# Layer 0's projection begins with a key group, and the first loads go by order of use

### What is the reference?

```python
def diff_attention(h, w_qkv, q_g, k_g, lam, subln_g, w_o, rel_table, layer_idx):   # h is rms_norm(x)
    q, k, v = jnp.split(h @ w_qkv, [qk_w, 2 * qk_w], axis=-1)      # each 2048 wide
    q = rms_norm(q.reshape(B, S, HEADS, 2, 64), q_g) * (64 ** -0.5)
    k = rms_norm(k.reshape(B, S, HEADS, 2, 64), k_g)
    ...                                      # softmax, difference of two maps, subln
    return o @ w_o
...
h = h + diff_attention(...); h = h + peer(...)      # layer 0
k, v = shared_kv(h)                                  # one K/V projection
h = h + sliding_window_attention(...); h = h + peer(...)   # layer 1
```

### What does the change do?

The first two groups change places: k0, q0, q1, k1 and so on, instead of q0, k0, q1, k1. `xf` is loaded in quarters, each behind the same quarter of `h`, and one pair of quarters ahead of each of units 0 to 3. The quarters of both tiles are turned in pairs, two pairs before the first matmul and one each before pieces 2 and 4; the far tile turns in banks 2 and 3 rather than 4 to 7. The splits of the first three pieces are interleaved with the turns, the squares of both norms move to pieces 4, 6 and 7, ScalarE touches its table once `ident` is there, and GpSimd issues the 11 constants once the last far quarter has landed.

```diff
-QKV = (("q", 0), ("k", 0), ("q", 1), ("k", 1), ("v", 0), ...
+QKV = (("k", 0), ("q", 0), ("q", 1), ("k", 1), ("v", 0), ...
+QUERY = tuple(QKV[g][0] == "q" for g in QK_GROUPS)
...
+        STARTED = (0, 1), (2,)
+        NEXT_TURNS = {3: 2, 5: 3}
+        NEXT_SQUARES = {4: (0, 1, 2), 6: (3, 4), 7: (5, 6, 7)}
...
-            bank = (5, 5, 6, 7)[c] if s == S_O0 else 4 + c
+            bank = {S_WINDOW: 4 + c, S_FAR: 2 + c % 2, S_O0: (5, 5, 6, 7)[c], S_PQ0: 4 + c}[s]
...
             if s == S_FAR:
-                pe.wait_ge(far_in, 16)
-                pe.wait_ge(ht_lo, lo_at(S_WINDOW, c))
+                pe.wait_ge(far_in[c], 16)
+                if c >= 2:
+                    pe.wait_ge(ht_lo, lo_at(S_FAR, c - 2))
...
# SyncE
-            for c in range(QUARTERS):
-                sp.dma_start(quarter(h, c), quarter(d["x_window"], c)).then_inc(x_in[c], 16)
             for unit, (name, i) in enumerate(RING_ORDER):
-                if unit == 1:
-                    sp.dma_start(xf[:, :], d["x_far"]).then_inc(far_in, 16)
+                if unit < QUARTERS:
+                    sp.dma_start(quarter(h, unit), quarter(d["x_window"], unit)).then_inc(x_in[unit], 16)
+                    sp.dma_start(quarter(xf, unit), quarter(d["x_far"], unit)).then_inc(far_in[unit], 16)
                 if by_queue(name):
...
# GpSimd
             g.dma_start(rel[:, :], d["rel"]).then_inc(rel_in, 16)
+            g.wait_ge(far_in[QUARTERS - 1], 16)
             g.dma_start(lam[:, :, :, :].rearrange("p a b e -> p (a b e)"), ...
...
# ScalarE (VectorE and TensorE likewise)
-                if g == 0 and x >= 3 and x < 3 + QUARTERS:
-                    square_act(a, N_WINDOW, x - 3, h)
-                if g == 1 and x == 0:
+                if slot in NEXT_TURNS:
+                    turn_hi(a, S_WINDOW, WINDOW_TILE, NEXT_TURNS[slot])
+                    turn_hi(a, S_FAR, FAR_TILE, NEXT_TURNS[slot])
+                for n in NEXT_SQUARES.get(slot, ()):
+                    square_act(a, (N_WINDOW, N_FAR)[n // QUARTERS], n % QUARTERS, (h, xf)[n // QUARTERS])
+                if slot == PIECES:
                     root_act(a, N_WINDOW)
-                if 6 <= slot < 6 + QUARTERS:
-                    turn_hi(a, S_FAR, FAR_TILE, slot - 6)
-                if g == 1 and 2 <= x < 2 + QUARTERS:
-                    square_act(a, N_FAR, x - 2, xf)
-                if g == 1 and x == 7:
+                if slot == PIECES + 1:
                     root_act(a, N_FAR)
...
+            a.wait_ge(start_in, 16)
+            nc.scalar.copy(junk[:, 0:1], ident[:, 0:1])
             a.wait_ge(ga_in, 16)
-            for c in range(QUARTERS):
+            for c in range(2):
                 turn_hi(a, S_WINDOW, WINDOW_TILE, c)
-            start_hi(a, "qkv")
+                turn_hi(a, S_FAR, FAR_TILE, c)
+                for n in STARTED[c]:
+                    split_hi(a, "qkv", n)
```

More of the change, by code:

```diff
@@ L64 @@
 QUEUED = ("qkv", "o0", "pq0")
-QKV = (("q", 0), ("k", 0), ("q", 1), ("k", 1), ("v", 0), ("q", 2), ("k", 2), ("v", 1), ("q", 3), ("k", 3), ("v", 2), ("v", 3))
+QKV = (("k", 0), ("q", 0), ("q", 1), ("k", 1), ("v", 0), ("q", 2), ("k", 2), ("v", 1), ("q", 3), ("k", 3), ("v", 2), ("v", 3))
 QK_GROUPS = tuple(g for g, (kind, _) in enumerate(QKV) if kind != "v")
+QUERY = tuple(QKV[g][0] == "q" for g in QK_GROUPS)
 V_GROUPS = tuple(g for g, (kind, _) in enumerate(QKV) if kind == "v")
@@ L359, in build @@
         x_in = [sem(f"x_in{c}") for c in range(QUARTERS)]
+        far_in = [sem(f"far_in{c}") for c in range(QUARTERS)]
         start_in, rel_in, ga_in, consts, subk_in = map(sem, ("start_in", "rel_in", "ga_in", "consts", "subk_in"))
-        far_in, g_in, kv_turned, kv_op = map(sem, ("far_in", "g_in", "kv_turned", "kv_op"))
+        g_in, kv_turned, kv_op = map(sem, ("g_in", "kv_turned", "kv_op"))
         brow_stored, stored = sem("brow_stored"), sem("stored")
@@ L555, in turned_bank, with turns @@
         def turned_bank(s, c):
-            bank = (5, 5, 6, 7)[c] if s == S_O0 else 4 + c
+            bank = {S_WINDOW: 4 + c, S_FAR: 2 + c % 2, S_O0: (5, 5, 6, 7)[c], S_PQ0: 4 + c}[s]
             return ps[:, bank, :].rearrange("p (x t) -> p x t", x=4)
+        def turns():
+            return [(s, c) for c in range(QUARTERS) for s in (S_WINDOW, S_FAR)] + [(s, c) for s in (S_O0, S_PQ0) for c in range(QUARTERS)]
         def hi_at(s, c):
-            return QUARTERS * s + c + 1
+            return turns().index((s, c)) + 1
         def lo_at(s, c):
-            split = [(s2, c2) for s2 in range(S_PQ0 + 1) for c2 in range(QUARTERS)
+            split = [(s2, c2) for s2, c2 in turns()
                      if not (s2 == S_O0 and c2 in PLAIN["o0"]) and not (s2 == S_PQ0 and c2 in PLAIN["pq0"])]
@@ L599, in turn_hi @@
         def turn_hi(a, s, tile, c):
-            a.wait_ge(turned, QUARTERS * s + c + 1)
+            a.wait_ge(turned, hi_at(s, c))
             to = slice(tile * P, (tile + 1) * P)
@@ L641, in norm_piece @@
         def norm_piece(i):
-            if i < K1 and i % 2 == 0:
+            if i < K1 and QUERY[i]:
                 return piece_q[:, :], squares[:, 0, :], 8
@@ L694, in piece_turn @@
             if i == 0:
-                pe.wait_ge(ht_lo, lo_at(S_FAR, 1))
+                pe.wait_ge(ht_lo, lo_at(S_WINDOW, 1))
             if i >= 1:
@@ L719, in piece_turn @@
                     last = nc.tensor.transpose(ps[:, bank, to], k1d[:, x, :, :].rearrange("p m e -> p (m e)"), ident[:, :])
-                elif i % 2 == 0:
+                elif QUERY[i]:
                     last = nc.tensor.transpose(ps[:, bank, to], piece_q[:, col], ident[:, :])
@@ L750, in piece_out @@
             ins.then_inc(qk_out, 1)
-        REL_BANK, SCORE_BANK, PROB_BANK, WEIGH_BANK = 1, 6, 7, 4
+        REL_BANK, SCORE_BANK, PROB_BANK, WEIGH_BANK = 3, 6, 7, 4
         def scores(pe, n):
@@ L1605, in qkv_beside @@
                     bias_rows()
-                if 6 <= slot < 6 + QUARTERS:
-                    turn_lo(v, S_FAR, FAR_TILE, slot - 6)
-                if g == 0 and x == 7:
+                if slot in NEXT_TURNS:
+                    turn_lo(v, S_WINDOW, WINDOW_TILE, NEXT_TURNS[slot])
+                    turn_lo(v, S_FAR, FAR_TILE, NEXT_TURNS[slot])
+                if slot == PIECES - 1:
                     mean_dve(v, link, N_WINDOW)
-                if g == 1 and x == 1:
+                if slot == PIECES:
+                    mean_dve(v, link, N_FAR)
+                if slot == PIECES + 1:
                     link(inverse_dve(v, N_WINDOW))
-                if g == 1 and x == 6:
-                    mean_dve(v, link, N_FAR)
-                if g == 2 and x == 0:
+                if slot == PIECES + 2:
                     link(inverse_dve(v, N_FAR))
@@ L1635, in take_qkv @@
                     if i >= 2:
-                        v.wait_ge(qk_turned, i - 1)
+                        v.wait_ge(qk_turned, QK_GROUPS.index(QKV.index((kind, t - 1))) + 1)
                     if kind == "q":
@@ L1715, in _ @@
             v.wait_ge(ga_in, 16)
-            for c in range(QUARTERS):
+            for c in range(2):
                 turn_lo(v, S_WINDOW, WINDOW_TILE, c)
-            start_lo(v, "qkv")
+                turn_lo(v, S_FAR, FAR_TILE, c)
+                for n in STARTED[c]:
+                    split_lo(v, "qkv", n)
             project_dve(v, "qkv", qkv_beside)
@@ L1754, in qkv_beside @@
             def qkv_beside(slot, g, x):
-                if 4 <= slot < 4 + QUARTERS:
-                    turn_pe(pe, S_FAR, slot - 4, xf)
+                if slot + 1 in NEXT_TURNS:
+                    turn_pe(pe, S_WINDOW, NEXT_TURNS[slot + 1], h)
+                    turn_pe(pe, S_FAR, NEXT_TURNS[slot + 1], xf)
                 if slot == PIECES - 1:
@@ L1769, in qkv_operand @@
                 if g == 0:
-                    pe.wait_ge(ht_lo, lo_at(S_WINDOW, c))
-                if g == 1:
                     pe.wait_ge(ht_lo, lo_at(S_FAR, c))
@@ L1884, in _ @@
             pe.wait_ge(start_in, 16)
-            for c in range(QUARTERS):
+            for c in range(2):
                 turn_pe(pe, S_WINDOW, c, h)
+                turn_pe(pe, S_FAR, c, xf)
             project_pe(pe, "qkv", qkv_tiles, qkv_free, qkv_operand, qkv_beside)
```

### Where does the old version spend its time?

How to read it: one execution, slowest core, us unless ns; L and a number is a source line. 1 busy time by engine, 2 the same in 40 slices (tenths; PEclk the granted TensorE clock), 3 DMA queues, 4 the chain that set the end, 5 groups by cost and what they waited for, 6 DMA issues and landing times.

```text
span 1474.7 us, 12226 instructions; the slowest of 8 cores (1457.3 to 1474.7 us)
## 1 busy us (share of the span) xinstructions
PE 1160.5 (79%) x3972; PEld 572.8 (39%) x3972; DVE 850.0 (58%) x1546; ACT 428.6 (29%) x904; POOL 319.3 (22%) x306
## 2 busy tenths in 40 slices
PE   4999999999989777777877777777999475565555
PEld 3777777756543222323332322233544211111111
DVE  3767676546886666665645454545223875454544
ACT  4756667455421221211211111112241121111111
POOL 2200010000133211211321211234341252222230
PEclk8999999999999999999999999999999777778786
DMA  9995775479899999999999999999999999999997
GB/s 279 288 293 184 219 244 180 176 250 310 329 426 430 427 428 426 429 428 429 426 429 428 428 427 429 428 428 420 421 420 421 418 392 426 428 428 430 426 428 313
DMA packets 51119, 551.89 MB, mean 374 GB/s; under 512 B 6304, under 2 KB 6544, under 8 KB 8816
## 3 DMA queue, kind: packets, MB, share of 16 engines
q0 software_dynamic: 38352, 464.54, 75.3%
q1 hardware_dynamic: 12704, 86.58, 17.7%
HBM read 549.78 MB, written 1.31 MB: 374 GB/s over the span
## 4 chain that ended last, share of the span: by engine, by line
DMA 48%; PE 36%; DVE 7%; issue 5%; ACT 2%; POOL 1%; another core or an unknown queue 0%; SPq 0%; POOLq 0%; DVEq 0%; ACTq 0%
DMA raw<-in_uv,idx 23%; DMA wide_h<-in_uv,idx 13%; PE ps L1382 8%; DMA wide_w<-in_uv,idx 7%; PE ps L524 6%; PE ps L526 5%; PE ps L525 5%; PE ps L512 4%; PE ps L1045 2%; DMA wide_w<-in_uv,lone 2%; DMA wide_h<-in_uv,lone 2%; PE ps L1034 2%; DMA raw<-in_qkv 1%; DVE raw L1337 1%; DVE wlo L462 1%
## 5 line engine op out<-in xcount | busy, mean ns | idle before, releaser
L1382 PE MATMUL ps<-raw,diag 128*128 128x512 f32 (+1 forms) x768 | 330.7, 694 | 138.1 <-ACT diag L1360 137.7
L1337 DVE CUSTOM_DVE_ANT_0 raw<-raw,xg 128x2048 f32<-128x2048 f32 x96 | 220.1, 2293 | 166.0 <-DMA raw<-in_uv,idx 165.9
L1382 PEld LDWEIGHTS ps<-raw,diag 128*128 128x128 f32 (+1 forms) x768 | 115.9, 189 | 353.5 <-ACT diag L1360 220.7
L1364 ACT ACTIVATE ga<-ua,rstd 128x1 f32<-128x1 f32 x192 | 57.1, 297 | 670.1 <-DVE ua L1337 670.1
L1382 PE MATMUL ps<-wide_h,diag 128*128 128x512 f32 (+1 forms) x384 | 165.9, 690 | 69.5 <-ACT diag L1360 64.1
L462 DVE TENSOR_TENSOR wlo<-raw,whi 128x1024 fp32r<-128x1024 f32 x128 | 155.9, 1223 | 96.0 <-ACT whi L455 95.1
L1382 PE MATMUL ps<-wide_w,diag 128*128 128x512 f32 (+1 forms) x384 | 160.3, 671 | 58.1 <-ACT diag L1360 57.5
L1305 POOL DMA_INDIRECT raw<-in_uv,idx x96 | 111.7, 1164 | 369.9 <-PE ps L1382 168.8
L524 PE MATMUL ps<-whi,hT 128*128 128x512 f32 x352 | 149.3, 424 | 18.4 <-DVE wlo L462 16.2
L455 ACT ACTIVATE whi<-raw 128x1024 fp32r<-128x1024 f32 x128 | 134.1, 1059 | 98.6 <-PE ps L526 89.0
L1337 DVE CUSTOM_DVE_ANT_0 wide_w<-wide_w,xg 128x2048 f32<-128x2048 f32 x48 | 110.0, 2292 | 78.7 <-DMA wide_w<-in_uv,idx 78.7
(11 more groups left out here) (259 smaller groups left out, 1054.1 us busy)
## 6 DMA issues: line engine op xcount, KB each, us to landing
raw<-in_qkv SPq DMA_DIRECT2D x48, 1024.0 KB, 15.6
raw<-in_o SPq DMA_DIRECT2D x16, 1024.0 KB, 5.0
raw<-in_pq SPq DMA_DIRECT2D x16, 1024.0 KB, 9.3
bias_sb<-bias_rows POOLq DMA_DIRECT2D x32, 128.0 KB, 11.4
raw<-in_uv,idx POOLq DMA_INDIRECT x96, 31.0
h<-in_x_window SPq DMA_DIRECT2D x4, 256.0 KB, 6.2
xf<-in_x_far SPq DMA_DIRECT2D x1, 1024.0 KB, 16.7
g_row<-in_g_ffn POOLq DMA_DIRECT2D x1, 1024.0 KB, 4.9
```

The lines of the kernel that those rows point to most:

```text
L1337: nc.vector.tensor_tensor_reduce(out=rows, in0=rows, in1=xg[:, :], scale=1.0, scalar=0.0, op0=ALU.mult, op1=ALU.add, accum_out=b["ua"][:, ...
L1364: nc.scalar.activation(b["ga"][:, k:k + 1], b["ua"][:, k:k + 1], ACT.Gelu_apprx_tanh, scale=rstd[:, norm:norm + 1]).then_inc(gelu_done, 1)
L1382: last = nc.tensor.matmul(to, peers[layer]["diag"][:, k % DIAGS, 0:width], place(unit)[:, q * NB:(q + 1) * NB], start=(k == 0), stop=(k == ...
```

### What were the times without the change?

| what | value |
|---|---|
| median of 3 runs | 1476.26 us (1474.82 to 1510.61) |
| the profiled execution's own time | 1476.69 us |
| its span, slowest core (core 2) | 1474.7 us |
| spans of the 8 cores | 1457.3 to 1474.7 us |
| granted clock, cores | 0.932 to 0.952 |
| busy: PE, DVE, ACT, POOL | 79%, 58%, 29%, 22% |
| DMA moved | 551.89 MB, 374 GB/s over the span |
| the chain that ended last | DMA 48%, PE 36%, DVE 7%, issue 5% |

### What did the forecast say?

Loads bind the start, TensorE the projections, the expert rows' DMA from 415 us on. Terms 15.5 + 4.3 + 19.6 + 4 + 27.5 = 71 us against 78.9: 8 us less, carried to the end, 1468.5 us, range 1462 to 1475.

### What happened to the run time?

Change in run time: -0.45%.

The changed kernel takes 0.9955 of the time before, 95% interval [0.9939, 0.9971]: 6.6 us less of 1476.85. Its two undisturbed runs were 1468.31 and 1469.0 us; the medians (1479.74 us for it) hold runs in which the cores of a die ran slower, and neither the ratios nor the mean spans of this document count such runs. The verdict is "same" by the 2% rule, and a gain of 0.45% is clear of the noise.

What follows compares the result with a forecast made beforehand.

Steps and rivals of the forecast that it cites:

- a gain of 8 us at the start: First three groups: they end at 71 us instead of 78.9, and the 8 us, 0.5%, carry to the end.
- The sum: First three groups: 15.5 + 4.3 + 19.6 + 4 + 27.5 = 71 us, where they ended at 78.9.
- a way to a slower end: Start: small interleaved loads and late constants land out of order, k0 waits, TensorE's clock falls; about 1482 us.
- First matmul near 15.5 us: Start: matmuls begin once both tiles' first two quarters and unit 0, the first 2 MB, have landed.
- Second unit there at 20.3 us: Group k0: unit 1, the third MB, lands like the far tokens before, 16.7 us from issue at 3.58.
- 24 matmuls at the slow pace until 24 us: Group k0: unit 0 feeds 24 matmuls, not 12, at 0.43 us each, lasting until about 24 us.
- ten slow ones: Group k0, in the sum: 4.3 us for ten slow matmuls, beside 19.6 us for the other 86.
- 1.5 us of wait for the third and fourth units: Group k0: units 2 and 3 land near 27 and 33 us, about when TensorE asks; 1.5 us allowed.
- q0 and q1 in 27.5 us: Second and third groups: 16 splits beside k0's evacuation and norm on VectorE, some 27.5 us for both.

### Why was the prediction right, and where its sum was off?

The forecast was 1468.5 us, 0.5% less, a gain of 8 us at the start that is carried to the end, because the kernel waits for loads at the start and is bound by TensorE and then by the experts' DMA behind it. The measured ratio is 0.9955 [0.9939, 0.9971], 6.6 us in place of 8; in a second set of runs of the same kernel, on another chip, it was 0.9974 [0.9963, 0.9985], 5.3 us. The mechanism held. The sum came near for one core through errors that cancel, and that core was not a typical one. The marker used below is VectorE's evacuation of the third group, its first copy of that group's results: it can be compared in all kernels, whatever the order of their groups.

- **The main cause.** TensorE waited less for its first 3 MB. On core 2 it had stood idle for 5.7 us behind the first 1 MB unit of weights, whose 12 matmuls were over before the second unit landed at 25.43 us, behind the far tokens. In the changed kernel the same unit feeds 24 matmuls, which start at 15.05 us in place of 17.17, and the second unit is there at 16.74. In the median of eight cores the third group's evacuation moves from 81.5 to 76.3 us and the first expert matmul from 411.2 to 405.7. On the four cores with the longest waits (2.7 to 5.7 us) the wait cost twice: behind it 9 to 11 matmuls began 0.43 us apart again, at a granted clock of 0.50, in place of 0.23. That is some 2 us more, an estimate from these rows (ten times 0.20). The prediction had no term for it.
- **Both halves of the change are needed, and their gains don't add.** With everything else of the change but q0 first, the third evacuation came at 79.9 us, 1.6 us earlier than before: q0 outruns tokens and ScalarE. With k0 first but the loads of before it came at 83.5, 2 us later than before: k0's first matmul waits for far tokens and starts at 21.9. Both together give 5.2 us. The mean over the eight cores' spans agrees, from 7 to 24 runs of each kernel on one chip: 1465.5 us before, 1463.2 with q0 first, 1465.6 with the loads of before, 1460.4 for both. So k0 first is worth 2.8 us on top of the loads and nothing without them. The slowest core shows less of it (1476.19, 1472.19, 1475.39 and 1470.85 us), since it lay 8.8 us above that mean in the changed kernel and 6.8 with q0 first. What the moved turns and squares and the earlier table load give was not measured apart from the loads.
- **The 11 constants behind the tokens** give 3.1 us at the first matmul (17.7 us with them at once, 14.6 without), 2.4 at the third evacuation and 1.6 in the mean span (1462.0 against 1460.4). The rest is lost on the way, as units come late to some cores. With the constants at once TensorE waited 4.7 to 4.8 us on every core between 16 and 100 us, with them behind the tokens 4.7 to 7.6. With the six that nothing needs yet moved on to about 140 us it was 4.7 to 5.1, though ScalarE still waited 4.0 to 7.8 us for units on seven cores. So the early start is behind these waits too, and the two causes are not fully told apart. The prediction had no term for this; it named late constants only as a way to a slower end.
- **First matmul near 15.5 us**: 14.2 to 15.1 on the eight cores. **Second unit there at 20.3 us**: 16.74 on core 2; with the constants at once it was 19.80, so most of the difference is theirs. **24 matmuls at the slow pace until 24 us**: wrong, and at odds with its own sum, which had ten slow ones; on core 2 six went about 0.43 us apart (five to twelve on the eight cores), the rest 0.23, and the first unit was done at 21.9. **1.5 us of wait for the third and fourth units**: none. Group k0 so took 25.9 us on core 2, not 27.9.
- **q0 and q1 in 27.5 us**: 29.9 on core 2, 40.96 to 70.81, with TensorE waiting 4.7 us for VectorE's low splits, beside which VectorE had k0's evacuation and norm; on core 4, which also waited for units, the fourth group began at 74.58. This term was 2.4 us too small. With k0's it gave 71 us for a measured 70.81.
- **The step that was mis-sized is the last, from one core to the metric.** The sum took the 78.9 us at which core 2 had finished three groups. Its third evacuation before was the latest of the eight (84.2 us against a median of 81.5), since its wait behind the first unit, 5.7 us, was the longest: the other seven waited 1.2 to 4.4. The prediction gave core 2's 8 us to the whole. Core 2 did gain them, 8.1 us at that mark and 9.7 in the span, but the slowest core is now core 4, which gained 5.4. The median core gained 5.2 us at the third evacuation and 5.5 at the experts, the mean span fell by 5.1, and the two measured gains of 6.6 and 5.3 us lie by that.

That constants on one queue hold up tokens on another goes with what the Trainium skill says in "DMA: Bandwidth & Descriptors", section "Queues, rings and completion order": each DMA engine takes turns between the queues it has work for, a packet at a time. The traces show the effect, though not the turns: on core 2, with the constants in flight on GpSimd's queue, SyncE's second window quarter, the third of its token loads, was turned at 15.96 us in place of 11.21.

### What carries over to other kernels?

Where a kernel starts bound by its loads, put first the work that does most with each byte, and order the loads so that its first operands need the fewest bytes ahead of them; either alone may give little or less than nothing. Small loads moved out of the start still land somewhere: look for a stretch where the ring of units is full, and let each have its own deadline. And measure such a gain on all cores, at one marker and by the mean of their spans, since the core that was slowest for want of a load hands its place to the next: here that mean told kernels 1.6 and 2.8 us apart whose measured times differed by no more than their noise.

### What did the hardware show beyond that?

The row of the granted clock can miss a cold start. The windows of core 0 of the changed kernel, 14 to 16 us (busy and instructions for PE, PEld, DVE, ACT and POOL, granted clock, DMA share, GB/s), show 1.00, that is 2.4 GHz, while its matmuls of 512 columns in that stretch start 0.43 us apart, and 0.23 apart after 18.1 us:

```profile
14.00:16.00 2.00, 2.00 (x7) 1.64 (x6) 1.91 (x7) 1.32 (x5) 0.00 (x0) 1.00 0.95 323
```

```profile
14.74 0.63 PE L523 MATMUL ps<-wlo,hT 128*128 128x512 f32 x1
15.17 0.63 PE L524 MATMUL ps<-whi,hT 128*128 128x512 f32 x1
...
18.36 0.40 PE L523 MATMUL ps<-wlo,hT 128*128 128x512 f32 x1
18.59 0.40 PE L524 MATMUL ps<-whi,hT 128*128 128x512 f32 x1
```

The Trainium skill, "TensorE: Matmul & The Clock Gate", section "Wait — 56ns, not 53.3ns?", gives 426.7 ns from start to start for 512 columns at 1.2 GHz and 215.7 at 2.4 GHz. The 0.43 us agree with the first; the 0.23 are 6% above the second. In the kernel before, the wait behind the first unit brought a second such slow stretch on core 2, matmuls from 27.89 to 31.87 us 0.43 apart, and there the row does show it. The changed kernel has one such stretch alone. The window of core 2 of the kernel before, 28 to 30 us:

```profile
28.00:30.00 2.00, 2.00 (x5) 1.61 (x6) 1.85 (x2) 1.61 (x4) 0.00 (x0) 0.50 1.01 356
```

On cores 0, 2, 3 and 4 of the kernel before, TensorE was idle for 2.7 to 5.7 us behind the first unit, and the granted clock read 0.50 behind it; on the other four it was idle for 1.2 to 1.7 us, and behind that the clock read 1.00 and the matmuls went 0.23 apart.

The store of the bias rows (766 KB, issued at 39 us in the changed kernel) took 13.9 to 17.7 us to land on the 16 cores of the changed kernel's two profiled executions, and in the two windows of 5 us from 45 on the DMA engines were as busy as ever but moved 227 and 178 GB/s on core 2, for 357 in the two before. The kernel before has the same store, with 15.1 to 17.9 us to landing. Whether it, rather than the constants, leaves so little reserve for q0 and q1 was not tried.
